# A decoder layer's GLU input: the remainders of four rows formed by GpSimd instead of VectorE

## The diff under test

In the walk through `ORDER`, the step `gl` goes from VectorE's program to GpSimd's, with the same operands. The second subtraction of a row waits for the first there, and raises `g_lo` as before.

```diff
@@ GpSimd's walk
+                elif kind == "gl":
+
+                    pool.wait_ge(g_hi, c + 1)
+                    n_t = lambda a: a.rearrange("p (n t) -> p n t", t=L)
+                    me(pool.tensor_tensor(n_t(XL[:, c, 0:TP]), ys[c][:, NS:NS + NL, :], n_t(XH[:, c, 0:TP]).bitcast(F32), ALU.subtract))
+                    me.sync()
+                    me(pool.tensor_tensor(XL[:, c, TP:T], ys[c][:, 0:NS, 0], XH[:, c, TP:T].bitcast(F32), ALU.subtract), g_lo)
@@ VectorE's walk
-                elif kind == "gl":
-                    dve.wait_ge(g_hi, c + 1)
-                    n_t = lambda a: a.rearrange("p (n t) -> p n t", t=L)
-                    me(split(n_t(XL[:, c, 0:TP]), ys[c][:, NS:NS + NL, :], n_t(XH[:, c, 0:TP])))
-                    me(split(XL[:, c, TP:T], ys[c][:, 0:NS, 0], XH[:, c, TP:T]), g_lo)
```

## The computation

```python
y = y.reshape(B, T, D_S5) + d_skip.astype(f32) * u32
y = jax.nn.gelu(y, approximate=False)
y = y * jax.nn.sigmoid(y @ w_glu.astype(f32))
```

## Where the time went without the edit

| | before |
|---|---|
| time, median of 3 | 1221.6 us |
| the profiled execution's own time | 1222.84 us |
| its span | 1221.1 us |
| granted TensorE clock, mean | 0.993 |
| busy PE / PEld | 1186.1 / 1136.9 us |
| busy DVE / ACT / POOL | 817.7 / 509.7 / 166.4 us |

### Profiler output for the unedited kernel

How to read it: one execution, slowest core, us unless ns; L and a number is a source line. 1 busy time by engine, 2 the same in 40 slices (tenths; PEclk the granted TensorE clock), 3 DMA queues, 4 the chain that set the end, 5 groups by cost and what they waited for, 6 DMA issues and landing times.

```text
span 1221.1 us, 23996 instructions
## 1 busy us (share of the span) xinstructions
PE 1186.1 (97%) x9676; PEld 1136.9 (93%) x9676; DVE 817.7 (67%) x1520; ACT 509.7 (42%) x852; POOL 166.4 (14%) x138
## 2 busy tenths in 40 slices
PE   7999999999988999998999999999999999999996
PEld 7988888998887999898999999999999999999995
DVE  6895767475888546798636864587448844786555
ACT  5411111246747515765413541354225521554335
POOL 5210000000000143300210012001200030001352
PEclk9999999999989999999999999999999999999998
DMA  7431322526426400312272227322641255122512
GB/s 292 110 120 46 87 72 81 176 90 176 128 90 225 178 9 27 141 51 55 64 268 97 63 54 243 122 55 65 212 161 53 55 183 183 53 62 64 191 41 100
DMA packets 82910, 138.74 MB, mean 114 GB/s; under 512 B 24992, under 2 KB 50592, under 8 KB 82792
## 3 DMA queue, kind: packets, MB, share of 16 engines
q1 hardware_dynamic: 82800, 137.21, 35.1%
HBM read 96.67 MB, written 39.50 MB: 112 GB/s over the span
## 4 chain that ended last, share of the span: by engine, by line
PE 86%; DVE 9%; ACT 3%; issue 2%; DMA 1%; SPq 0%; ACTq 0%; DVEq 0%
PE psum L1883 31%; PE psum L1855 15%; PE psum L1588 14%; PE psum L1966 6%; PE psum L1607 6%; PE psum L1654 4%; PE psum L1577 1%; PE psum L1705 1%; PE psum L1701 1%; DVE XL L2113 1%; DVE R L2480 1%; PE psum L1689 1%; DVE wl L2528 1%; PE psum L1665 1%; PE psum L1772 1%
## 5 line engine op out<-in xcount | busy, mean ns | idle before, releaser
L1883 PE MATMUL psum<-XH,wh 128*128 128x258 f32 x640 | 181.3, 283 | 1.7 <-ACT ub L1293 1.4
L1883 PE MATMUL psum<-XH,wl 128*128 128x258 f32 x640 | 181.0, 283 | 0.0
L1883 PE MATMUL psum<-TR,wh 128*128 128x258 f32 x640 | 180.9, 283 | 0.0
L1883 PE MATMUL psum<-XL,wh 128*128 128x258 f32 x640 | 179.9, 282 | 0.0
L1539 POOL TENSOR_TENSOR wl<-raw,wh 128x512 fp32r<-128x512 f32 (+2 forms) x36 | 57.7, 1608 | 567.9 <-ACT wh L1242 557.2
L1883 PEld LDWEIGHTS psum<-XH,wh 128*128 128x128 f32 x640 | 121.0, 189 | 2.3 <-issue 2.3
L1855 PE MATMUL psum<-AH,wl 128*128 128x344 f32 x384 | 123.1, 320 | 0.0
L1855 PE MATMUL psum<-AL,wh 128*128 128x344 f32 x384 | 123.1, 320 | 0.0
L1855 PE MATMUL psum<-AH,wh 128*128 128x344 f32 x384 | 122.9, 320 | 0.0
L1883 PEld LDWEIGHTS psum<-XL,wh 128*128 128x128 f32 x640 | 121.5, 190 | 0.1
L1883 PEld LDWEIGHTS psum<-XH,wl 128*128 128x128 f32 x640 | 120.9, 189 | 0.0
(11 more groups left out here) (384 smaller groups left out, 2826.8 us busy)
## 6 DMA issues: line engine op xcount, KB each, us to landing
raw<-in_w_up SPq DMA_DIRECT2D x44, 512.0 KB, 3.9
ub<-rscr SPq DMA_DIRECT2D x16, 516.0 KB, 4.7
rscr<-ub SPq DMA_DIRECT2D x16, 516.0 KB, 3.5
raw<-in_w_dn SPq DMA_DIRECT2D x32, 256.0 KB, 3.0
raw<-in_w_units SPq DMA_DIRECT2D x15, 512.0 KB, 5.0
fscr<-st SPq DMA_DIRECT2D x10, 516.0 KB, 3.0
R<-in_xT SPq DMA_DIRECT2D x8, 516.0 KB, 6.5
RS<-rscr SPq DMA_DIRECT2D x8, 516.0 KB, 4.7
```

What stands on the lines that cost most here:

```text
L1883: ins = nc.tensor.matmul(psum[:, bank, 0:QW], a[:, k * P:(k + 1) * P], x, start=(start and p_ == 0), stop=(stop and p_ == 2), skip_group_c ...
```

## On the chip

Change in run time: +0.34%.

The changed kernel takes 1225.44 us (median of 8 runs, 1224.61 to 1228.67) against 1221.44 us of the kernel before in the same session (1220.85 to 1223.19). The ratio is 1.0034, with a 95% interval of 1.0026 to 1.0043 (the plain quotient of the medians is 1.0033): the change costs about 4.0 us. The profiled execution took 1228.67 us, the slowest of the eight, with a span of 1227.0 us; it had already lost 1.3 us before the first row of remainders (ScalarE's pass over the recurrence starts at 307.43 us there, at 306.12 us before).

A forecast was written before the change was run, and what follows sets the result against it. TensorE was taken as busy for 97% of the span, sharing the end of this stretch with VectorE and ScalarE. The sum was 1221.6 - 0 + 0.4 = 1222.0 us, range 1219.4 to 1225.0.

The forecast's parts named there:

- The first two subtractions: Rows 0 and 1, about 2.1 us each on VectorE, which then idles 2.08 and 1.23 us awaiting TensorE's bank; booked 0.
- The gain of the last two: Rows 2 and 3: VectorE's decay products start about 2.9 us earlier, given back at the weight split at 339.35; booked 0.
- ScalarE, which by the prediction waits for none of this: ScalarE runs without a gap from 322.85 to its pass of 338.28, none of it waiting for the subtractions.
- GpSimd takes 2.4 to 4 us for a row: Last remainder ready at 333 to 337 instead of 332.0, TensorE's first GLU pass 1 to 5 us later; booked +0.4 us.
- rival in the prediction: ScalarE's passes move up or later order profits, keeping some of 4.4 us: about 1219 us; faster by over 0.2%: 0.17.

## Afterwards

### Why the prediction was wrong

The main cause of the loss: GpSimd's subtraction of row 1 (the second of the four rows of remainders) stops a product of VectorE with two operands in SBUF for 2.65 us (3.34 instead of 0.69 us). Behind that product, in VectorE's order, stands the copy that frees a bank of PSUM for TensorE, and TensorE waits 2.31 us for it. With rows 0 and 1 alone on GpSimd the kernel took 1225.08 us against 1221.74 us before (ratio 1.0032, 1.0021 to 1.0044), 3.3 of the 4.0 us; with rows 2 and 3 alone on GpSimd it took 1222.12 us; with GpSimd clearing rows 0 and 1 three times, about 3 us of work that reads nothing, it took 1221.73 us.

- *The first two subtractions are worth nothing to VectorE, because it stands idle right after each of them; booked as 0.* This is the step that failed. The idle time is real: with the two subtractions taken from VectorE and clearings put on GpSimd the time did not move. But the prediction looked at these rows only for what VectorE is rid of, and did not ask what GpSimd's subtracting does to the operations that VectorE has left. That term was missing from the sum, put at nothing without a reason, and it measured 3.3 us.
- *The gain of the last two is given back where VectorE's next split of a weight tile waits 1.04 us for ScalarE; booked as 0.* The slack is real, but the 0 came out by another way, which is luck. VectorE did start its products earlier, at 328.54 instead of 331.94 us, but two of them were then stopped themselves (2.94 and 2.51 us with rows 2 and 3 alone on GpSimd, 0.68 and 0.19 us before): 4.6 us of stops against the 4.5 us that VectorE was rid of. There was no gain left to give back; the slack took up delay instead, and the wait fell from 1.04 to 0.17 us. ScalarE, which by the prediction waits for none of this, waited 0.56 us for VectorE there.
- *GpSimd takes 2.4 to 4 us for a row, TensorE's first GLU pass starts 1 to 5 us later, and slack covers most of it; +0.4 us.* Right in the sizes: GpSimd took 3.05 to 3.40 us over 1024 tokens, and with rows 2 and 3 alone on GpSimd the pass waited 3.72 us and started at 335.22 instead of 332.18 us. That kernel took 0.38 us more than the kernel before, but the ratio, 1.0006 (0.9998 to 1.0015), does not tell this from nothing, and stops of VectorE that the prediction did not have are part of it: that 0.38 meets 0.4 is in part luck. To let TensorE wait row by row did not help the changed kernel: 1226.55 us.
- The range, 1219.4 to 1225.0 us, ended 0.4 us below the measured 1225.44 us, and no rival in the prediction had this mechanism.

The rows to see it by were in the trace of the kernel before, in another stage. Its timeline around 74 us, where GpSimd splits a weight tile while VectorE works on small operands that also lie in SBUF:

```profile
74.05 2.35 POOL L1466 TENSOR_TENSOR wl<-raw,wh 128x1024 fp32r<-128x1024 f32 x1 [10.49 <-ACT wh L1037]
74.09 2.36 DVE L2243 TENSOR_TENSOR ta<-prm,PW 128x32 f32<-128x32 f32 x1
76.37 0.18 DVE L2244 TENSOR_TENSOR ta<-prm,PW 128x32 f32<-128x32 f32 x1
```

The same small product takes 2.36 us beside GpSimd and 0.18 us after it.

A second size varies from run to run. In the profiled execution of the changed kernel TensorE left its 2.31 us wait at the lower of its two clock levels, with 0.63 us instead of 0.39 us a pair of matmuls and a granted clock of 0.50 from 318.8 to 322 us, and was 4.1 us late after this stage, less what it had lost before it. In that with rows 0 and 1 alone on GpSimd it left a wait of the same 2.31 us at a granted clock of 1.00 and was 2.5 us late in the same sense. These two executions took 1228.67 and 1225.15 us. The mean clocks of the single executions point the same way: the three of the changed kernel above 1227 us have 0.992 or 0.993, its five others 0.994 to 0.996. But with TensorE waiting row by row one execution of 1227.5 us has 0.995, so this does not account for all of the spread.

The Trainium skill has the rule for the stop of VectorE, on the page "SBUF — State Buffer", section "Who interferes with whom": "A DVE instruction with two SBUF inputs contends with a GpSimd instruction that reads SBUF, not with one that only writes it". This case agrees on both halves: 3.34 us beside a subtraction, 0.69 us beside a clearing.

### What to carry to other kernels

Work moved to an idle GpSimd is not free for VectorE: count the operations with two SBUF operands that VectorE will have under way while GpSimd reads, and add GpSimd's remaining time to the first of them. An idle engine also comes to the work earlier than the busy one did, and so beside other operations: row 1 was subtracted at 314.48 us on GpSimd and at 321.31 us on VectorE. Whether a stop costs anything is decided by what stands behind it in VectorE's order: one stop of 2.65 us ahead of a copy that frees a bank cost 3.3 us, two of about 2.3 us ahead of slack cost 0.4 us or nothing. A trace of the kernel before, where GpSimd and VectorE already overlap, shows the effect as one operation much longer than its equals.

### What the runs showed of the hardware

VectorE was stopped for as long as GpSimd's operation still ran, not slowed in proportion: the 128x32 product took 2.51 us and ended 0.05 us after GpSimd, the 128x512 product, 0.69 us long before, took 3.34 us and ended 0.56 us after it. Which of the two starts first counts: the product of 314.43 us, 0.05 us ahead of GpSimd's start, kept its 0.69 us. The stop also goes the other way: GpSimd's subtraction over 8 sample tokens took 0.20 or 0.21 us five times, and 0.53 to 0.58 us in the seven cases in which it began during a two-operand product of VectorE or together with it; each of the seven ended 0.05 to 0.07 us after that product. Operations with an operand in PSUM went on beside a GpSimd subtraction at full speed: the eight state updates of 311.30 us took 3.10 us as before, and the copy of 337.44 us took 0.29 us. GpSimd needed 3.05 to 3.40 us for the 1024 tokens of a row, read with a stride, and 0.20 to 0.58 us for its 8 sample tokens, these stops included; VectorE needed 2.10 to 2.25 us for both.
